# Gate rows spread by transfers in a hybrid decoder step on eight cores

### What does this kernel compute?

```python
def _adaln(c, w_ada, b_ada):
    mod = jax.nn.silu(c) @ w_ada + b_ada
    return jnp.split(mod[:, None, :], 6, axis=-1)   # shift1 scale1 gate1 shift2 scale2 gate2

def _post(x, f, gate, g, b):
    return _layer_norm(ALPHA * x + gate * f, g, b)

# one layer, prompt (mp: 1 row a core) and sample (ms: 16 rows a core, each for 8 tokens)
h   = _modulate(x, m[0], m[1])
mix = concat(attention(h), spatial_gating(h)) @ w_o
x   = _post(x, mix, m[2], ln1_g, ln1_b)
h   = _modulate(x, m[3], m[4])
x   = _post(x, (silu(h @ w_gate) * (h @ w_up)) @ w_down, m[5], ln2_g, ln2_b)
```

### What was edited?

Gate chunks 10 and 11 are multiplied with the 17 columns of `siluT`, into 17 rows of one bank. VectorE adds the bias into 17 rows of scratch, SyncE stores them to a tensor in memory, and behind the loads of the first residual tiles nine transfers read them back: one copies the prompt's row to 128 partitions of `gate2`, and eight put the 16 sample rows to every eighth partition of `gate_s`. The first close of the FFN waits for these nine. Chunks 4 and 5 stay as they were. The transposes of x no longer wait for VectorE's work on a chunk. The issues of the first FFN weights stand at the end of periods 11, 12 and 13 in GpSimd's program instead of at the beginning of periods 12, 13 and 14.

```diff
--- before.py
+++ after.py
@@ -90,7 +90,7 @@
 ADA_NO = {}
 _n = 0
 for _c in range(12):
-    _n += 2 if _c // 2 in (2, 5) else 1
+    _n += 2 if _c // 2 == 2 else 1
     ADA_NO[_c] = _n
 
 
@@ -155,6 +155,7 @@
     sgv = dout("sgv", [128, 512])
 
 
+    g2d = nc.dram_tensor("g2d", [17, D], F32, kind="Internal").ap()
     x1d = nc.dram_tensor("x1d", [NQ * 128, D], F32, kind="Internal").ap()
 
     es = ExitStack()
@@ -335,6 +336,7 @@
         d_xa = [sem("d_xa%d" % n) for n in range(2)]
         d_res = [sem("d_res%d" % n) for n in range(2)]
         d_y = [sem("d_y%d" % n) for n in range(2)]
+        d_g2d, d_gate = sem("d_g2d"), sem("d_gate")
         d_wga, d_wua = sem("d_wga"), sem("d_wua")
         d_wgb = [sem("d_wgb%d" % n) for n in range(3)]
         d_wub = [sem("d_wub%d" % n) for n in range(3)]
@@ -392,7 +394,7 @@
 
         def gate_banks(c):
 
-            return {4: (5, 4), 5: (2, 3)}.get(c, (7, 5))
+            return {4: (5, 4), 5: (2, 3)}[c]
 
         def mix_bank(p):
 
@@ -441,6 +443,20 @@
                 if q >= 2:
                     e.wait_ge(d_y[q % 2], 16 * (q // 2))
                 e.dma_start(out=res[q % 2], in_=x1d[q * 128:(q + 1) * 128, :]).then_inc(d_res[q % 2], 16)
+
+            def store_gate(c):
+
+                cols = slice((c % 2) * 512, (c % 2) * 512 + 512)
+                e.wait_ge(s_ada, ADA_NO[c])
+                e.dma_start(out=g2d[:, cols], in_=mtmp[0:17, :]).then_inc(d_g2d, 16)
+
+            def spread_gate():
+
+                e.wait_ge(d_g2d, 32)
+                e.dma_start(out=gate2[:], in_=g2d[0:1, :].broadcast_to([128, D])).then_inc(d_gate, 16)
+                e.wait_ge(s_txr, SMP)
+                for t in range(8):
+                    e.dma_start(out=gate_s[t:128:8, :], in_=g2d[1:17, :]).then_inc(d_gate, 16)
 
             def store_y(q):
                 e.wait_ge(s_y, q + 1)
@@ -491,6 +507,9 @@
                     e.dma_start(out=vwin, in_=kvf[:, 128:256]).then_inc(d_okv, 16)
                 if mixed(p - 2):
                     store_x1(p - 3)
+                for c in ADA_IN.get(p, ()):
+                    if c // 2 == 5:
+                        store_gate(c)
                 if p == PREP_FOR[0] + 1:
                     load_xa(1)
                 if p == SMP:
@@ -498,6 +517,7 @@
                     e.dma_start(out=sgv, in_=gvf).then_inc(d_osgv, 16)
             load_res(0)
             load_res(1)
+            spread_gate()
 
             for i in range(2):
                 e.dma_start(out=lnv[:, i, :], in_=vecs[3 + i:4 + i, :].broadcast_to([128, D])).then_inc(d_ln, 16)
@@ -641,18 +661,6 @@
                     load_ada(8)
                 if p in (5, 6, 7):
                     load_ada(p + 4)
-                if p == 12:
-
-                    e.wait_ge(s_tsg, SMP)
-                    load_half(wga, w_gate, 0, d_wga)
-                if p == 13:
-                    load_half(wua, w_up, 0, d_wua)
-                if p == 14:
-
-                    e.wait_ge(s_adamm, ADA_NO[11])
-                    load_piece(wgb, w_gate, 0, d_wgb)
-                    load_piece(wub, w_up, 0, d_wub)
-                    load_piece(wgb, w_gate, 1, d_wgb)
                 if p == NPOS:
 
                     e.wait_ge(s_zu, NQ)
@@ -674,6 +682,18 @@
                     terms_x(p + 2)
                 if p in PREP:
                     terms_h2(PREP[p])
+                if p == 11:
+
+                    e.wait_ge(s_tsg, SMP)
+                    load_half(wga, w_gate, 0, d_wga)
+                if p == 12:
+                    load_half(wua, w_up, 0, d_wua)
+                if p == 13:
+
+                    e.wait_ge(s_adamm, ADA_NO[11])
+                    load_piece(wgb, w_gate, 0, d_wgb)
+                    load_piece(wub, w_up, 0, d_wub)
+                    load_piece(wgb, w_gate, 1, d_wgb)
 
             e.wait_ge(d_x1[0], x1_stored(15)[1])
             e.wait_ge(d_x1[1], x1_stored(16)[1])
@@ -698,20 +718,24 @@
 
 
         def pe_program(e):
-            def ada_gate(c, p):
+            def ada_gate(c):
 
                 wa = ring[c % NSLOT].rearrange("p (k n) -> p k n", k=8)
                 e.wait_ge(d_ring[c % NSLOT], 16 * (c // NSLOT + 1))
                 e.wait_ge(s_sTe, 1)
                 for n, grp in enumerate((1, 0)):
-                    if c // 2 == 5:
-                        e.wait_ge(s_ada, ADA_NO[c - 1] - (c % 2 if n == 0 else 0))
-                        if n:
-                            e.wait_ge(s_gl, p)
                     for k in range(8):
                         ins = e.matmul(out=bank(gate_banks(c)[n]), lhsT=siluTe[:, grp, k, :], rhs=wa[:, k, :],
                                        start=(k == 0), stop=(k == 7))
                     ins.then_inc(s_adamm, 1)
+
+            def ada_rows(c, b):
+
+                wa = ring[c % NSLOT].rearrange("p (k n) -> p k n", k=8)
+                e.wait_ge(d_ring[c % NSLOT], 16 * (c // NSLOT + 1))
+                for k in range(8):
+                    ins = e.matmul(out=bank(b)[0:17, :], lhsT=siluT[:, k, :], rhs=wa[:, k, :], start=(k == 0), stop=(k == 7))
+                ins.then_inc(s_adamm, 1)
 
             def ada_mod(c, b):
 
@@ -728,8 +752,6 @@
                     e.wait_ge(s_xn, p + 1)
                     if p > 1:
                         e.wait_ge(s_gl, p - 1)
-                        if p - 1 in ADA_IN:
-                            e.wait_ge(s_ada, ADA_NO[ADA_IN[p - 1][-1]])
                 elif p > 1:
                     e.wait_ge(s_gu, p - 1)
                 for c in range(4 * half, 4 * half + 4):
@@ -882,8 +904,7 @@
                     e.wait_ge(s_txr, p - 1)
                 if p + 1 in ADA_IN:
 
-                    c = ADA_IN[p + 1][-1]
-                    e.wait_ge(s_ada, ADA_NO[c] - (1 if c // 2 in (2, 5) else 0))
+                    e.wait_ge(s_ada, ADA_NO[ADA_IN[p + 1][-1]])
                 if p + 1 in KEYS_IN:
                     e.wait_ge(s_kTc, KEYS_IN[p + 1] + 1)
                 for c in range(8):
@@ -1011,8 +1032,8 @@
                 if p == GATE_IN:
 
                     e.wait_ge(s_ex, 2 * (p - 1))
-                    ada_gate(4, p)
-                    ada_gate(5, p)
+                    ada_gate(4)
+                    ada_gate(5)
                     e.wait_ge(s_ada, ADA_NO[5])
                 if p - 1 == SMP:
                     values_samples()
@@ -1024,8 +1045,8 @@
                     project_v(p)
                     transpose_qk(p)
                     for c in ADA_IN.get(p, ()):
-                        if c // 2 in (2, 5):
-                            ada_gate(c, p)
+                        if c // 2 == 5:
+                            ada_rows(c, 7)
                         else:
                             ada_mod(c, 7)
                     if p in KEYS_IN:
@@ -1327,22 +1348,22 @@
 
             def ada(c):
                 before = ADA_NO[c - 1] if c else 0
-                if c // 2 in (2, 5):
+                if c // 2 == 2:
                     cols = slice((c % 2) * 512, (c % 2) * 512 + 512)
-                    gate = gate1 if c // 2 == 2 else gate2
-                    if c // 2 == 2:
-                        e.wait_ge(s_vec, 4)
-                    else:
-                        e.wait_ge(d_bg2, 16)
-                    if c // 2 == 5:
-
-                        e.wait_ge(s_txr, SMP)
-                    for n, (b, dst) in enumerate(zip(gate_banks(c), (gate_s, gate))):
+                    e.wait_ge(s_vec, 4)
+                    for n, (b, dst) in enumerate(zip(gate_banks(c), (gate_s, gate1))):
 
                         e.wait_ge(s_adamm, before + n + 1)
                         if n:
                             e.wait_ge(s_ada, before + 1)
-                        e.tensor_tensor(out=dst[:, cols], in0=bank(b), in1=gate[:, cols], op=ALU.add).then_inc(s_ada, 1)
+                        e.tensor_tensor(out=dst[:, cols], in0=bank(b), in1=gate1[:, cols], op=ALU.add).then_inc(s_ada, 1)
+                elif c // 2 == 5:
+                    cols = slice((c % 2) * 512, (c % 2) * 512 + 512)
+                    e.wait_ge(d_bg2, 16)
+                    if c == 11:
+                        e.wait_ge(d_g2d, 16)
+                    e.wait_ge(s_adamm, before + 1)
+                    e.tensor_tensor(out=mtmp[0:17, :], in0=bank(7)[0:17, :], in1=gate2[0:17, cols], op=ALU.add).then_inc(s_ada, 1)
                 else:
                     m = {0: 0, 1: 1, 3: 2, 4: 3}[c // 2]
                     b = bank(2 + c % 2 if c < 4 else 7)
@@ -1493,6 +1514,8 @@
                 xt = res[q % 2]
                 f_ = bank(dn_bank(q), 2)
                 e.wait_ge(s_dn, q + 1)
+                if q == 0:
+                    e.wait_ge(d_gate, 9 * 16)
                 own.done(e.tensor_tensor(out=f_, in0=f_, in1=(gate_s if q == SQ else gate2)[:], op=ALU.mult))
                 e.wait_ge(d_res[q % 2], 16 * (q // 2 + 1))
                 own.settle()
@@ -1614,8 +1637,7 @@
                 if p == NPOS:
                     close_half(p - 2, 1)
```

(6 more changed lines are left out.)

### Where does the old version spend its time?

How to read it: one execution, slowest core, us unless ns; L and a number is a source line. 1 busy time by engine, 2 the same in 40 slices (tenths; PEclk the granted TensorE clock), 3 DMA queues, 4 the chain that set the end, 5 groups by cost and what they waited for, 6 DMA issues and landing times.

```text
span 867.3 us, 15512 instructions; the slowest of 8 cores (856.1 to 867.3 us)
## 1 busy us (share of the span) xinstructions
PE 776.2 (89%) x5227; PEld 436.0 (50%) x5227; DVE 431.8 (50%) x912; ACT 335.6 (39%) x581; POOL 255.6 (29%) x349
## 2 busy tenths in 40 slices
PE   0267988988899798998999999999999999999995
PEld 0223444554454454564546654665466546654872
DVE  3312475867676767623265326531653165316416
ACT  2135567986696888524202310331033103310210
POOL 1413267766576766640010001000100010001001
PEclk9998999999999999999999999999999999999998
DMA  9999979981129994699514001300240023002201
GB/s 147 151 171 185 151 93 186 189 185 53 65 93 197 189 200 109 133 210 190 99 73 146 2 1 73 147 2 1 73 146 2 1 73 122 1 1 73 74 2 48
DMA packets 48871, 87.98 MB, mean 101 GB/s; under 512 B 9477, under 2 KB 29925, under 8 KB 48762
## 3 DMA queue, kind: packets, MB, share of 16 engines
q0 software_dynamic: 33888, 37.62, 31.6%
q1 hardware_dynamic: 14906, 49.37, 17.3%
HBM read 106.25 MB, written 20.32 MB: 146 GB/s over the span
## 4 chain that ended last, share of the span: by engine, by line
PE 58%; DMA 16%; DVE 10%; issue 6%; POOL 4%; ACT 4%; DVEq 1%; SPq 0%; POOLq 0%; ACTq 0%
PE ps L965 18%; PE ps L938 16%; PE ps L942 16%; DMA RX<-xp 5%; DMA RX<-w_up 3%; DMA W<-w_in 3%; PE ps L742 3%; DVE RX L1464 2%; DVE ps L1460 2%; PE ps L712 1%; DVE st L1290 1%; DMA RX<-xs 1%; PE ps L903 1%; DMA expsink<-sinks 1%; DMA RR<-xp 1%
## 5 line engine op out<-in xcount | busy, mean ns | idle before, releaser
L1209 ACT ACTIVATE sg<-ps 128x384 f32<-128x384 f32 (+1 forms) x132 | 62.1, 471 | 332.8 <-PE ps L938 332.8
L1489 DVE TENSOR_TENSOR RH<-sg,ps 128x384 bf16<-128x384 f32 (+1 forms) x132 | 70.1, 532 | 175.8 <-PE ps L942 135.8
L965 PE MATMUL ps<-W,RH 128*128 128x512 bf16 x704 | 152.9, 379 | 0.0
L742 PE MATMUL ps<-W,RH 128*128 128x512 bf16 (+1 forms) x552 | 124.0, 376 | 5.2 <-ACT gate L1226 1.4
L965 PEld LDWEIGHTS ps<-W,RH 128*128 128x128 bf16 x704 | 68.8, 98 | 82.4
L551 POOL TENSOR_SCALAR rsP<-mvP 128x1 f32<-128x1 f32 x17 | 14.6, 861 | 292.7 <-DVE mvP L1292 286.3
L938 PE MATMUL ps<-RH,RX 128*128 128x384 bf16 (+1 forms) x528 | 92.8, 319 | 2.7 <-DMA RX<-w_up 2.2
L942 PE MATMUL ps<-RH,RX 128*128 128x384 bf16 (+1 forms) x528 | 92.7, 319 | 0.0
L942 PE MATMUL ps<-RH,WA 128*128 128x384 bf16 (+1 forms) x528 | 91.9, 317 | 0.0
L938 PE MATMUL ps<-RH,WA 128*128 128x384 bf16 (+1 forms) x528 | 91.9, 317 | 0.0
L742 PEld LDWEIGHTS ps<-W,RH 128*128 128x128 bf16 x552 | 54.8, 103 | 62.0 <-issue 21.5
(11 more groups left out here) (173 smaller groups left out, 981.1 us busy)
## 6 DMA issues: line engine op xcount, KB each, us to landing
RX<-w_ada POOLq DMA_DIRECT2D x12, 1024.0 KB, 22.8
RR<-x1d SPq DMA_DIRECT2D x24, 512.0 KB, 3.6
x1d<-RX SPq DMA_DIRECT2D x17, 512.0 KB, 7.7
yp<-RR SPq DMA_DIRECT2D x15, 512.0 KB, 2.6
RX<-xp SPq DMA_DIRECT2D x12, 512.0 KB, 8.9
xa<-x1d SPq DMA_DIRECT2D x10, 512.0 KB, 5.4
W<-w_down POOLq DMA_DIRECT2D x1, 3584.0 KB, 36.1
WA<-w_gate POOLq DMA_DIRECT2D x1, 2816.0 KB, 28.0
```

Of the source, the lines that this page charges most:

```text
L742: ins = e.matmul(out=out[:, 0:w], lhsT=hT[:, k, :], rhs=w_in_sb[:, k, c0:c0 + w], start=(k == 0), stop=(k == 7))
L965: ins = e.matmul(out=bank(b + half), lhsT=hidT[:, f, t * 128:(t + 1) * 128], rhs=wd_sb[:, f, half * 512:(half + 1) * 512], start=(f == 0), ...
L1209: e.activation(out=sg[:, (f % 2) * 384:(f % 2) * 384 + N], in_=bank(2 * (f % 2))[:, 0:N], func=AF.Silu).then_inc(s_si, 1)
L1489: e.tensor_tensor(out=hidT[:, f, 0:N], in0=sg[:, (f % 2) * 384:(f % 2) * 384 + N], in1=bank(2 * (f % 2) + 1)[:, 0:N], op=ALU.mult).then_in ...
```

### How long did it take before?

| | before |
|---|---|
| time, median of 3 runs (range) | 866.74 us (863.33 to 868.59) |
| profiled execution, time and span of its slowest core | 869.24 us, 867.3 us |
| spans of the 8 cores | 856.1 to 867.3 us |
| TensorE / VectorE / ScalarE / GpSimd busy | 89% / 50% / 39% / 29% |
| chain that ended last | TensorE 58%, DMA 16%, VectorE 10% |
| mean DMA share, 380 to 420 us | 1.04, 1.05, 1.18, 1.12 in its four 10 us stretches |
| TensorE's waits for w_up pieces, 330 to 425 us | 2.2 us, in 2 waits, the longest 1.1 us |
| landing of a transfer: x tile (mixers) / ln2 vectors | 8.9 us / 17.8 us (medians) |

### What was expected?

TensorE bounds the mixers' end, the last up piece's landing the first FFN group: 2.8 us saved against 3.2 us for the spread. Net was put between nothing and the removed products, taken as 1 us: 865.5 us, range 861 to 870.

### What happened to the run time?

The kernel now needs 0.8% more time.

| | before | after |
|---|---|---|
| time, median of 10 runs each | 866.6 us | 872.78 us |
| ratio to before, 95% interval | | 1.008 [1.006, 1.01] |
| profiled execution, time and span of its slowest core | 869.24 us, 867.3 us | 870.66 us, 869.1 us |
| spans of the 8 cores | 856.1 to 867.3 us | 854.5 to 869.1 us |
| span of a core, mean of all cores and executions | 858.5 us | 865.7 us |

The forecast was 865.5 us, range 861 to 870; the time lies above the range. The medians are over all executions; the ratios and the mean spans leave out those in which the cores of a die ran at a lower granted clock. The mean span of before is from the executions made beside the experiments. The two profiled executions differ by less than the medians, because the one of before is long for its kernel: its cores average 861.4 us, against that 858.5 us.

A forecast was written before the change was run, and what follows sets the result against it.

The forecast's parts named there:

- The price of the spread: Ahead of the last up piece's landing: 1.05 MB at the hardware queue's mean 329 MB per ms costs about 3.2 us.
- The prediction's own slower case: First FFN group: the spread shares the engines worse than the mean rate, last pieces 6 us later, about 870 us.
- the two stores of the rows: Gate chunks 10 and 11: two added stores of 68 KB, listed as added with no time of their own.
- The products taken away: Gate chunks 10 and 11: 2 x 1.75 + 0.35 = 3.8 us off, about 2.8 us left after input-transfer waits.
- The moved weight issues: GpSimd periods at the mixers' end: issues move with no instruction between, order stays, so nothing moves.
- The later parts: After the first FFN group's weights land: bound by TensorE and unchanged.
- TensorE's earlier arrival: First FFN group: weights land where they did, so TensorE arrives earlier and waits longer; net gain taken as 1 us.

### Why was the prediction wrong?

The forecast was 865.5 us, 1 us less than before, and the measured time is 872.8 us. The main cause: the nine spreading transfers share the DMA engines with the FFN's last weight pieces, for which TensorE is already waiting. With these transfers alone issued behind the last w_down piece, and all else of the change kept, the kernel took 865.5 us, 0.9993 of the kernel before (interval 0.9973 to 1.0013), where the changed kernel takes 1.008 of it. On the mean core (the mean span of all cores and executions) they cost 7.0 us. The prediction had this mechanism and named the stretch, but priced it at 3.2 us.

- **The price of the spread, the term that was mis-sized.** The prediction divided 1.05 MB by the hardware queue's mean rate over the whole span, 329 MB per ms, and got 3.2 us. Measured, the 1 MB w_up piece for which TensorE waits in the FFN's first group takes 40.6 us from issue to landing instead of 34.8 us (medians of the cores), 5.8 us more, and the last w_up piece 31.3 instead of 26.9 us. Half the bytes, added to the kernel before with nothing else, cost 2.6 us on the mean core, where that rate gives 1.6 us; the whole spread cost 7.0 us, more than twice its 3.2 us. The mean rate takes in the rest of the FFN, where 512 KB stores and loads of tiles land in 2.6 and 3.6 us (medians); here the DMA share is above 1 from 360 to 420 us. The prediction's own slower case, 6 us of delay and 870 us, was nearly what happened, and it was given too little weight.
- **What a wait costs beyond itself.** The prediction counted the delay of the landing alone. On the changed kernel's slowest core TensorE stood 6.6 us, and its next 16 products took 5.0 us instead of 2.6 us; the granted clock in the 10 us that hold the wait was 0.66, and the mean over the whole span fell from 0.980 to 0.975. With 1.9 us of waiting, as in the kernel before or with the spread late, the stretch from the first w_down issue to the first down product took 68 to 69 us, and 74.2 us in the changed kernel.
- **A wait that was not seen.** The prediction named the two stores of the rows, 68 KB in all, and put them at nothing. Both chunks go through one scratch tile, so VectorE's second chunk waits until the first one's store has landed, 13.6 us after its issue, and TensorE stood 3.6 us (median of the cores) in period 13 behind it. The step of period 12 shrank by 2.1 us, as the products say, and that of period 13 grew by 3.2 us. With the rows written in place, so that this wait is gone, the kernel took 872.2 us, and 1.6 us less on the mean core: it is real, and minor, since TensorE then waits for an input tile in period 14 and longer for the weights at the FFN's start.
- **The products taken away.** Expected were 3.8 us, of which 1 us would be lost in the next two periods to input tiles that wait among the weights. The removal was there: with the rows in place the steps of periods 12 and 13 were 2.2 and 1.6 us shorter than before. A loss of that kind was there too: the step of period 14 was 1.7 us longer, as its input tile landed 13.9 us after its issue instead of 9.8 us and TensorE waited 5.0 us for it (medians of the cores). With the spread late as well, the kernel took 863.4 us, 0.9958 of the kernel before (interval 0.9941 to 0.9976), and 1.9 us less on the mean core, where the prediction kept 2.8 us.
- **The moved weight issues.** They were read as no move at all, from the program's order. In both traces each stands between the same two GpSimd instructions.
- **The later parts.** From the first down product to the end all kernels take 442.6 us, as forecast.

The Trainium skill, in "DMA: Bandwidth & Descriptors", section "Queues, rings and completion order", says that each DMA engine takes turns between the queues that have work for it. This trace agrees: on the slowest core the spread was issued 10 us after the waited-for w_up piece, on SyncE's queue, and its last transfer landed 8 us ahead of it; the piece took 5.8 us longer than in the kernel before (medians of the cores). An earlier issue on one queue did not protect it from another.

The sum also gave TensorE's earlier arrival some worth, 1 us of gain, although the chain said that the landing of the weights decides. By its own terms that landing came 2.8 us earlier and 3.2 us later, so 0.4 us late, and it should have forecast no gain.

### What carries over to other kernels?

Ahead of moving a load, ask who waits for the DMA engines at the place where it will be issued, and price it there, by what the neighbours' landings do, not by the queue's mean rate. A load whose reader comes 50 us later can wait on the semaphore of the last urgent transfer; here that one line was worth 7 us. A store out of a scratch tile gives the tile back only when it has landed, which took 13.6 us for 34 KB beside weight transfers: write small results where they can stay. Look also at what stands behind such a store in its queue: here the next input tile took about 14 us instead of 9.8 us to land in every kernel with the store, though no run separated the two.

### What did the runs show that was not expected?

- The same 64 KB transfers landed in 16.6 us beside the weight pieces and in 2.4 us behind them.
- The spread's 1.05 MB cost 7.0 us and the ln2 loads' equal bytes, next in the same queue, 3.7 us. The count of transfers is not the reason, as two did no better than nine; the reason stays open.
- After a wait of 6.6 us TensorE ran at about half rate for 5.0 us (granted clock 0.51), which lost 2.4 us, a third on top of the wait itself.
- Taking one wait away uncovered another: with the rows in place TensorE no longer stood in period 13, and stood 5.0 us in period 14, for an input tile that had been late all along.
